# Unread TensorE products in three waits of a two-layer decoder trunk, and a square root placed ahead of a wait

### What is the reference?

```
for l in range(DEPTH):                      # DEPTH = 2, x is (1, 512, 1024) f32
    h = rms_norm(x, norm_mix[l])
    P = split(h @ w_in[l])                  # four mixers: diff attention, mLSTM, HGRN2, NSA
    x = x + concat(mixers(P)) @ w_out[l]
    t = rms_norm(x, norm_ffn[l])
    g_sel  = argmax(softmax(t @ w_group + b_group))            # 1 of 4 groups
    top2   = top_k(softmax(t @ w_expert + b_expert)[g_sel], 2) # 2 of 8 experts
    for e in 32 experts:                    # D_EXPERT = 256
        act = silu(t @ w_gate[e]) * (t @ w_up[e]) * gate[e]
        out = out + act @ w_down[e]
    x = x + out
```

### What does the change do?

Helper `kept_busy(t, n)` issues n products of the 128x128 identity with a 128x512 f32 constant into a PSUM bank that the next real product will overwrite. Nobody reads them. They stand ahead of the waits of "rk" (5) and "rb" (6), ahead of the first gathered block (4), ahead of the weights' wait in each block of the register loop (2), and at the second layer's entry once the first chunk of x is ready (3). ScalarE computes one square root of a constant into an unread cell ahead of each layer's first square.

```diff
+        idle = small(1)
...
+            def kept_busy(t, n):
+
+                for _ in range(n):
+                    pe.matmul(t[:, :], ident, K[:, K_SEG:K_SEG + SEQ], start=True, stop=True)
...
             def route(l):
                 t = take(pe, (l, "rk"))
+                kept_busy(t, 5)
                 pe.wait_ge(s["sel_ready"], l + 1)
...
                 t = take(pe, (l, "rb"))
+                kept_busy(t, 6)
                 for i in range(2 * NC):
...
                     pe.wait_ge(m["tr_copied"], e + 1)
                     i = slot(e, u)
-                    pe.wait_ge(m[f"gu_in{i}"], n * 32)
                     if not static or e >= 2:
                         pe.wait_ge(m["act_ready"], e - 1)
+                    if not static:
+                        kept_busy(psum[2 + u], 2)
+                    pe.wait_ge(m[f"gu_in{i}"], n * 32)
...
+                kept_busy(psum[1], 4)
                 turn_tokens(0, 0)
                 blocks(pe, more, step)
...
             for l in range(LAYERS):
+                if l:
+                    x_ready(pe, l, 0)
+                    kept_busy(take(pe, (l, "ht", 0, 0)), 3)
                 input_turned(l, 0)
...
             act.wait_ge(s["const_in"], 16)
             for l in range(LAYERS):
+                sc.then(act.activation(idle, K[:, K_HALF:K_HALF + 1], ACT.Sqrt))
                 square(l, 0)
```

### What did one profiled run look like?

One profiled execution on the slowest core, in us unless ns is written; L12 is line 12 of the kernel. 1 busy time (PEld: TensorE's weight loads), 2 busy tenths in 40 slices (PEclk: granted clock), 3 DMA queues, 4 the chain that ended last, 5 costly groups with the idle time before them and its releaser, 6 DMA issues.

```text
span 1456.9 us, 19273 instructions
## 1 busy us (share of the span) xinstructions
PE 1295.5 (89%) x7426; PEld 803.5 (55%) x7426; DVE 583.0 (40%) x1383; ACT 414.5 (28%) x863; POOL 146.5 (10%) x158
## 2 busy tenths in 40 slices
PE   5999999898994999988489999998989869999883
PEld 5455758676453555544264567586764535555441
DVE  2364428777215222111253652387761332221113
ACT  4332133476041111111145121335750401111110
POOL 0000000000001233322100000000000013332220
PEclk9999899899995999999789998997989869999996
DMA  7111312001846999999742013210029469999995
GB/s 232 58 62 43 130 59 87 1 1 36 341 185 246 406 417 417 416 417 414 276 131 78 30 30 134 71 58 1 1 79 402 153 263 415 417 417 415 418 396 210
DMA packets 83258, 304.57 MB, mean 209 GB/s; under 512 B 24352, under 2 KB 34848, under 8 KB 55392
## 3 DMA queue, kind: packets, MB, share of 16 engines
q1 hardware_dynamic: 71968, 286.51, 50.1%
q0 software_dynamic: 11200, 16.83, 3.1%
HBM read 294.87 MB, written 28.33 MB: 222 GB/s over the span
## 4 chain that ended last, share of the span: by engine, by line
PE 87%; DVE 6%; issue 4%; DMA 2%; ACT 1%; SPq 0%; POOLq 0%; DVEq 0%; POOL 0%; ACTq 0%
PE bank L964 19%; PE bank L690 18%; PE bank L948 9%; PE bank L693 9%; PE bank L1063 8%; PE bank L748 4%; PE bank L766 3%; PE bank L936 3%; PE bank L980 2%; DVE area L1457 2%; PE bank L757 2%; PE bank L826 2%; PE bank L804 1%; PE bank L813 1%; PE bank L864 1%
## 5 line engine op out<-in xcount | busy, mean ns | idle before, releaser
L690 PE MATMUL bank<-area 128*128 128x256 f32 (+3 forms) x896 | 264.0, 454 | 0.0
L964 PE MATMUL bank<-area 128*64 128x256 f32 x1856 | 233.2, 408 | 21.3 <-issue 19.7
L690 PEld LDWEIGHTS bank<-area 128*128 128x128 f32 x896 | 173.3, 196 | 78.5 <-issue 56.8
L1457 DVE TENSOR_TENSOR area<-bank,C 128x512 f32<-128x512 f32 x78 | 54.0, 692 | 358.9 <-PE bank L936 334.0
L964 PEld LDWEIGHTS bank<-area 128*64 128x64 f32 x1856 | 145.8, 147 | 89.4 <-issue 30.9
L948 PE MATMUL bank<-area 128*64 128x512 f32 x544 | 131.7, 605 | 1.5 <-DVE area L2025 1.5
L693 PE MATMUL bank<-area 128*128 128x512 f32 x288 | 126.4, 595 | 0.0
L1063 PE MATMUL bank<-area 128*128 128x512 f32 x256 | 113.4, 603 | 2.3 <-DVE area L1425 2.3
L1221 ACT ACTIVATE area<-bank 64x256 f32<-64x256 f32 x68 | 25.6, 377 | 303.8 <-PE bank L964 303.8
L1111 POOL DMA_INDIRECT area<-h_rows,area x68 | 69.4, 1020 | 266.6 <-PE bank L936 221.1
L1091 POOL MEMSET area<- 128x1024 f32 x2 | 1.9, 952 | 878.9 <-PE bank L891 878.9
(11 more groups left out here) (292 smaller groups left out, 1432.5 us busy)
## 6 DMA issues: line engine op xcount, KB each, us to landing
area<-moe_w_down SPq DMA_DIRECT2D x68, 1024.0 KB
area<-moe_w_gate SPq DMA_DIRECT2D x58, 1024.0 KB
area<-moe_w_up SPq DMA_DIRECT2D x58, 1024.0 KB
area<-w_in SPq DMA_DIRECT2D x8, 2048.0 KB, 8.4
X<-moe_w_gate SPq DMA_DIRECT2D x10, 1024.0 KB
X<-moe_w_up SPq DMA_DIRECT2D x10, 1024.0 KB
area<-w_out SPq DMA_DIRECT2D x4, 2048.0 KB, 8.1
area<-y_rows SPq DMA_DIRECT2D x8, 1024.0 KB, 8.0
```

The source lines that it names most:

```text
L690: last = pe.matmul(t[:, 0:n], hT[:, k, c * P:(c + 1) * P], w[:, k, a:a + n], start=(k == 0), stop=(k == KD - 1))
L964: last = pe.matmul(psum[2 + u][SLOTS * j:SLOTS * (j + 1), 0:FF], hgT[:, u, k % 4, SLOTS * (k // 4):SLOTS * (k // 4 + 1)], wgu[i][:, j, k, ...
L1457: return dve.tensor_tensor(o, a, c, ALU.mult)
```

### What were the times without the change?

| what | value |
|---|---|
| time before, median of 3 runs (range) | 1451.79 us (1450.85 to 1456.97) |
| span of the profiled execution | 1456.9 us |
| its own measured time | 1456.97 us |
| TensorE busy, share of the span | 1295.5 us, 89% |
| VectorE, ScalarE busy | 583.0 us, 414.5 us |
| mean granted TensorE clock | 0.928 |
| mean DMA rate | 209 GB/s |
| granted clock, second layer's entry: 725 to 730, 730 to 735, 735 to 740 us | 0.50, 0.50, 0.68 |
| first transposes of that entry | 729.98 us, after 16.73 us of idle time |
| TensorE idle ahead of "rk", ahead of "rb", ahead of the first gathered block (first layer) | 6.08, 6.38, 5.99 us |
| TensorE idle ahead of the two blocks of the register loop (first layer) | none, 1.68 us |

### What was expected?

It took DMA to bound most experts and half clock to slow routing; 5.0 us from routing and first blocks, 1.0 from the loop, about 1 from the entry and 0.3 from the root gave 7.3 us less: 1445 us, range 1438 to 1453.

### Faster or slower?

Faster: a run takes 0.88% less time than it did.

The changed kernel took 1442.5 us (median of 5 runs, 1437.51 to 1444.08), beside 1456.97 us for five runs of the kernel before on the same chip (1450.85 to 1459.52). The ratio is 0.9912, with a 95% interval of 0.9886 to 0.9937: faster by 12.8 us, between 9 and 17. The ratios in this document are not the quotients of the medians printed beside them (that would be 0.9901 here) and lie up to 0.0011 from those. Timed a second time it gave 1441.66 us against 1453.10 us, ratio 0.9931 (0.9910 to 0.9952). The profiled execution has a span of 1440.7 us and a mean granted clock of 0.952, for 1456.9 us and 0.928 before.

A forecast was written before the change was run, and what follows sets the result against it.

The forecast's parts named there:

- The first block and its transposes: First expert block behind routing: full clock wins 2.0 us, its transposes some 0.4 us; 1.7 us counted after late filling's cost.
- Through most of the experts time is won only by starting the weights' stream earlier: Most expert blocks: DMA queue saturated at 414 GB/s; the first block starts the stream earlier by freeing its weights.
- "rk" can win at most 1.35 us and "rb" nearly nothing: Routing: VectorE idled 1.35 us for the token-count products, 0.8 us counted; it idled only 0.18 us for the row-table products.
- Filling at a mixture of full and half clock ends about when the wait ends: Routing: five filling products take 4.4 us at full clock or 8.8 us at half, in a wait of 6.1 us.
- The register loop: Loop blocks: filling delays the first by 1.8 us, the second takes 3.67 us for 6.65 us; net win 0.5 us a layer.
- The second layer's entry: Start of layer two: gains about 1 us, since its projection no longer starts at half clock.
- The square root: ScalarE's table load: mostly hidden, as ScalarE waits for the second chunk of x; 0.3 us counted.

### Why was the prediction right in direction and too small in size?

"Filling" is here the unread products that the change adds, "rk" the products of routing that count tokens per expert, and "rb" those that build the table of token rows. The main cause of the measured gain is that TensorE no longer waits idle ahead of its slow stretches, so that the granted clock is at 1.00 and not at 0.50 when the real products come. The number that shows it: with all filling in place the kernel takes 0.9912 of its time before (0.9931 when timed again), and with the same filling products cut from 512 to 32 columns, at the same places, 0.9995 (0.9972 to 1.0018), the clock in routing at 0.50 again and the first block of the first layer at 5.79 us for 3.67 us. This agrees with the Trainium skill, "TensorE: Matmul & The Clock Gate", Part 1, section "What's actually happening": "the default state is throttled, and activity releases the throttle."

The time said was 1445 us, from 1451.79 us, or 0.47% less; measured were 1442.5 and 1441.66 us, both inside the range of 1438 to 1453 us, and 0.88% and 0.69% less than the kernel before beside them. The time came nearer than the gain: 7.3 us were counted, and 12.8 and 10.0 us measured, beside runs of the kernel before with medians of 1456.97 and 1453.10 us. Faster by over 0.5% was given the same chance, 0.46, as within 0.5%. Point by point:

- **The first block and its transposes: right, but the cost of late filling was put too small.** Said was a gain of 2.0 and 0.4 us a layer, and 1.7 us after what late filling costs. From the start of the transposes to the end of the block the traces have 7.48 us before and 4.98 us after in the first layer, 7.74 and 4.98 us in the second: 2.5 and 2.8 us. The last filling took some 1.8 us of that back in the first layer, so that 0.7 us stayed, and 0.7 us in the second (25.57 us behind the last router product for 24.92 us without it), so that 2.1 us stayed.
- **Through most of the experts time is won only by starting the weights' stream earlier: the traces agree, and don't prove it.** The unrolled blocks after the first take 221.79 us before and 220.65 us after in the first layer, 222.13 and 220.54 us in the second; the shift from routing goes through.
- **"rk" can win at most 1.35 us and "rb" nearly nothing: right, but 0.8 us was counted of it and nearly all was won.** Both waits of VectorE, 1.35 and 0.18 us, are gone, and with routing's filling but without the last four products the gathered rows came 1.60 us sooner. That this term was too small and the block's too large, 0.8 and 1.7 us for 1.6 and 0.7 us, makes the first layer's sum of 2.5 us come out near the measured 2.3 us by luck.
- **Filling at a mixture of full and half clock ends about when the wait ends: right for "rk", wrong for the last four.** The four products ahead of the first gathered block took 6.47 us and ended some 1.8 us after the rows had come (27.06 us against 25.28 us behind the last router product). In the second layer they took 5.17 us, and from the last router product to the end of the first block the second layer won 3.8 us, the first 2.3 us. Counted were 2.5 us for each layer: near for the first, 1.3 us short for the second. With routing's filling alone the two layers won 2.5 and 2.6 us, so the 1.3 us stand only in the two traces of the full change. There five filling products ahead of the second layer's "rk" took 4.54 us for 6.24 us, as the clock rose sooner; why isn't settled.
- **The register loop: right in mechanism and sign, too small in size.** The second block was said to start 1.9 us later and to take 3.67 us for 6.65 us, which is a win of 1.1 us, but 0.5 us a layer was counted, without a reason for the difference. In the pair of traces it starts 2.1 us later in the first layer (11.70 for 9.57 us behind the last unrolled down product) and takes 3.67 us, and the layers win 0.85 and 0.98 us, and with the loop's filling alone the kernel took 0.9984 (0.9968 to 0.9999). But kernels without that filling have anything from 14.65 to 16.54 us from the last unrolled down product to the end of the loop's second block, for a steady 15.3 us with it; against the average of four of them (15.42 and 16.37 us) the gain is 0.1 us in one layer and 1.1 us in the other.
- **The second layer's entry: the term was too small.** Counted was about 1 us. From the last down product of the first layer to the third group of transposes of the second it took 26.48 and 26.30 us in two traces of the full change, for an average of 28.84 us in four traces without filling there: 2.4 us. With the entry's filling alone it took 28.07 us, 0.8 us less, as the clock fell again in the projection. What made the difference stays open.
- **The square root: the step whose reasoning failed, though a small one.** Its table load was taken to be mostly hidden, 0.3 us, by ScalarE's wait for the second chunk of x. At the second layer's entry it is hidden: from the first square to the first transposes it took 4.96 us before and 4.95 us after. At the start of the program it isn't. The kernel before loads one table for the square and, at 9.44 us, another for the root, and the first transposes wait for it. From ScalarE's first activation to the first transposes it took 4.88 us, and takes 4.14 us with the root first, which is 0.7 us. The third group of transposes started at 22.38 us on average in three traces with the root first and at 23.29 us in five without it. The load is 1.28 us long. The Trainium skill, "ScalarE: Activation LUTs", section "What ACT_TABLE_LOAD costs", has about 1283 ns for the load, which this trace shows too, and adds a drain of about 1380 ns to every switch of sets; here the load began 0.02 us after the instruction ahead of it ended and the root began 0.01 us after the load, so the measured price is the load alone.

The terms for the entry, the root, the second layer's routing and the loop were together some 4 us short (1.4, about 0.5, 1.3 and 0.8 us), and 1.3 us of it, perhaps more, is a clock that rose sooner in these traces. The parts add up within their intervals: routing's filling alone 0.9962, the entry's 0.9984, the loop's 0.9984 and 0.7 us of the root make some 11 us, for 12.8 and 10.0 us measured.

### What carries over to other kernels?

Where TensorE waits for a small serial computation and the next real work is on the critical path, products that nobody reads can keep the clock up; price them at half clock (an estimate of 1.76 us for this f32 product of 512 columns, twice the 0.88 us at full clock; the slowest four here took 6.47 us), since what overruns the wait is paid in full, as the last four products here show: 6.47 us in a wait of about 4.5 us. Check by a run with the same instructions made narrow whether the clock is what gains. And look at the first microseconds of a program for a table load on ScalarE between two dependent steps: a call of the later function ahead of the first wait can move it out of the path, and may save a second load.

### What did the runs show of the hardware that was not expected?

The clock's rise behind a pause is not the same twice, even in code that nobody touched. The output projection of the first layer is preceded by the same waits in both kernels (5.55 and 1.15 us); a window at its start, before and then after:

```profile
370.00:375.00 5.00, 3.93 (x9) 1.82 (x10) 0.71 (x1) 0.00 (x0) 0.00 (x0) 1.00 0.66 149
```

```profile
370.00:375.00 5.00, 5.00 (x8) 2.02 (x7) 0.00 (x0) 0.00 (x0) 0.00 (x0) 0.60 0.95 292
```

The one is at full clock when the projection starts at 371.07 us; in the other it starts at 369.38 us and the clock is still at 0.60 from 370 to 375 us. The projection takes 41.27 or 43.56 us. In the second layer it is the other way about, 43.47 us before and 41.27 us after. One such chance moves the time by 2.2 or 2.3 us, more than the loop's filling wins in both layers by the traces (1.8 us), and the ten to thirty-one runs of one kernel spread over 6 to 13 us. The Trainium skill, "TensorE: Matmul & The Clock Gate", Part 1, section "What's actually happening", warns that the number of slow products at a kernel's start differs from run to run of the same kernel. These rows show the like behind a pause in mid-kernel. In the changed kernel the five filling products ahead of "rk" took 6.24 us in the first layer and 4.54 us in the second layer of the same execution.
